# Splitting an output half product into two parts, spread over the heads of an attention step

## The edit

A half product is done in two parts of two row blocks of `w_out` (6 matmuls each), in order, into the same bank. Rows before row 10 that aren't spread have a part at each of the four heads of a step; the half products of rows 6 and 7 have their parts at the second and third head. The first half of those not spread gathers in the value bank of the step that it stands in, which is empty until that step's first value product at its fourth head; the second half stays in bank 0. So the half product waits for the bank to be emptied (`u_evac`), and the value product waits for VectorE's add (`out_added`). The add stands one head after the second part.

```diff
-        SPREAD = {(42, 0): (6, 0), (43, 0): (6, 1), (44, 0): (7, 0), (45, 0): (7, 1)}
+        SPREAD = {42: (6, 0), 43: (6, 1), 44: (7, 0), 45: (7, 1)}
         SPREAD_ROWS = (6, 7)
 
         def projected(t, h):
 
-            if (t, h) in SPREAD:
-                return SPREAD[t, h]
+            if t in SPREAD:
+                return (*SPREAD[t], h - 1) if h in (1, 2) else None
             m = row_at(t, 2)
-            return (m, h // 2) if h in (0, 2) and m is not None and m not in SPREAD_ROWS else None
+            return (m, h // 2, h % 2) if m is not None and m not in SPREAD_ROWS else None
+
+        def finished(t, h):
+
+            found = projected(t, h - 1) if h else projected(t - 1, HALF - 1)
+            return found[0:2] if found and found[2] else None
...
+        def shares_value_bank(m, hf):
+            return hf == 0 and m < TAIL and m not in SPREAD_ROWS
+
         def out_bank(m, hf):
+
+            if shares_value_bank(m, hf):
+                return value_bank(merge_step(m) + 2)
             return bank(5 if hf and m >= TAIL else 0)
...
                     if t >= 2:
                         pe.wait_ge(u_evac, t - 1)
+                    if row_at(t, 2) is not None and shares_value_bank(row_at(t, 2), 0):
+                        pe.wait_ge(out_added, 2 * row_at(t, 2) + 1)
...
-            def project_out(m, hf):
-                if hf == 0:
+            def project_out(m, hf, part):
+                if hf == 0 and part == 0:
                     pe.wait_ge(ylo_done, m + 1)
                     if m % TB == 0:
                         pe.wait_ge(zw_lo, 2 * HALF * (m // TB + 1))
-                if m > TAIL:
-                    pe.wait_ge(out_added, 2 * m - 1 + hf)
-                elif m == TAIL:
-                    pe.wait_ge(out_added, 2 * m)
-                    pe.wait_ge(masked, NHEAD)
-                elif m or hf:
-                    pe.wait_ge(out_added, 2 * m + hf)
-                for j in range(HALF):
+                if part == 0:
+                    if m > TAIL:
+                        pe.wait_ge(out_added, 2 * m - 1 + hf)
+                    elif m == TAIL:
+                        pe.wait_ge(out_added, 2 * m)
+                        pe.wait_ge(masked, NHEAD)
+                    elif shares_value_bank(m, hf):
+                        pe.wait_ge(u_evac, merge_step(m) + 1)
+                    elif m in SPREAD_ROWS:
+                        pe.wait_ge(out_added, 2 * m + hf)
+                    elif m:
+                        pe.wait_ge(out_added, 2 * m)
+                for j in (2 * part, 2 * part + 1):
...
-                last.then_inc(zo_done, 1)
+                if part:
+                    last.then_inc(zo_done, 1)
...
-                if projected(t, h - 1):
-                    add_rows(*projected(t, h - 1))
+                if finished(t, h):
+                    add_rows(*finished(t, h))
```

## The computation

```python
proj = rms_norm(x) @ w_in                       # q, k, v of 3 groups, 8 heads of 128; gate
for g, (window, dil) in enumerate(((128, 1), (512, 4), (2048, 16))):
    q, k = rotary(rms_norm(q_g)), rotary(rms_norm(k_g))
    o_g, lse_g = dilated_window_attention(q, k, v_g, dil, window // (2 * dil))
weights = softmax(stack(lse))                   # over the 3 groups
y = sum_g(weights_g * o_g) * silu(gate)
x = x + y @ w_out                               # y: 1024 x 1024, w_out: 1024 x 1024
```

## The kernel as it stood

| | before |
|---|---|
| median of 3 runs | 1693.97 us (1692.35 to 1694.02) |
| the profiled execution | 1692.24 us, span 1690.4 us |
| TensorE matmul busy | 1658.2 us (98%) |
| VectorE, ScalarE, GpSimd busy | 1137.7, 839.9, 272.5 us |
| TensorE busy, 1540 to 1600 us | 59.49 of 60 us |
| TensorE busy, 1600 to 1660 us | 56.01 of 60 us |
| VectorE busy, 1600 to 1660 us | 42.81 of 60 us |
| granted clock from 1300 us on | 1.00 |

### Profiler output for the unedited kernel

One profiled execution on the slowest core, in us unless ns is written; L12 is line 12 of the kernel. 1 busy time (PEld: TensorE's weight loads), 2 busy tenths in 40 slices (PEclk: granted clock), 3 DMA queues, 4 the chain that ended last, 5 costly groups with the idle time before them and its releaser, 6 DMA issues.

```text
span 1690.4 us, 23715 instructions
## 1 busy us (share of the span) xinstructions
PE 1658.2 (98%) x8256; PEld 1395.5 (83%) x8256; DVE 1137.7 (67%) x1961; ACT 839.9 (50%) x1948; POOL 272.5 (16%) x292
## 2 busy tenths in 40 slices
PE   6999999999999999999999999999999999999999
PEld 6888888778888787888888888888888889988877
DVE  5886677687985786586867356784468346656575
ACT  5443333442431463475655247573455277885453
POOL 2000000004321100141323013140023000005440
PEclk9999999999999999999999999999999999999999
DMA  6133333484520424232332524232334656766774
GB/s 189 51 124 117 127 106 100 162 311 150 174 73 28 145 100 152 97 124 92 110 119 82 174 68 138 94 120 88 117 119 157 216 175 226 233 215 216 246 262 156
DMA packets 146276, 243.12 MB, mean 144 GB/s; under 512 B 17264, under 2 KB 55152, under 8 KB 145136
## 3 DMA queue, kind: packets, MB, share of 16 engines
q1 hardware_dynamic: 141264, 224.31, 39.8%
q10 hardware_dynamic: 4896, 17.30, 2.8%
HBM read 161.75 MB, written 79.82 MB: 143 GB/s over the span
## 4 chain that ended last, share of the span: by engine, by line
PE 89%; DVE 5%; DMA 2%; ACT 2%; issue 2%; POOL 0%; SPq 0%; ACTq 0%; DVEq 0%
PE pair L1182 25%; PE pair L1184 25%; PE pair L1183 25%; PE pair L1497 4%; PE pair L1469 4%; PE pair L1427 3%; PE pair L1477 2%; DMA raw<-in_pool_w_in_dram 1%; DMA raw<-in_pool_w_group_dram 1%; PE pair L1203 1%; ACT w L2314 0%; DVE w L1707 0%; DMA xs<-in_x_dram 0%; DVE xs L1663 0%; DVE w L1657 0%
## 5 line engine op out<-in xcount | busy, mean ns | idle before, releaser
L1182 PE MATMUL pair<-w,turnh 128*128 128x512 f32 x640 | 249.1, 389 | 1.2 <-DVE turnl L1714 1.2
L1184 PE MATMUL pair<-w,turnl 128*128 128x512 f32 x640 | 249.0, 389 | 0.0
L1183 PE MATMUL pair<-w,turnh 128*128 128x512 f32 x640 | 249.0, 389 | 0.0
L1182 PE MATMUL pair<-w,hTh 128*128 128x512 f32 x544 | 213.8, 393 | 1.2 <-DVE xs L1663 0.8
L1184 PE MATMUL pair<-w,hTl 128*128 128x512 f32 x544 | 212.0, 390 | 0.0
L1183 PE MATMUL pair<-w,hTh 128*128 128x512 f32 x544 | 211.7, 389 | 0.0
L2573 ACT ACTIVATE both<-pair 128x512 f32<-128x512 f32 x160 | 94.2, 592 | 177.7 <-PE pair L1184 167.5
L2074 DVE TENSOR_TENSOR both<-pair,both 128x512 f32<-128x512 f32 x120 | 81.6, 687 | 111.7 <-PE pair L1184 111.3
L2584 ACT ACTIVATE dump<-both 128x128 f32<-128x128 f32 x384 | 119.3, 311 | 64.0 <-DVE both L2074 51.5
L1182 PEld LDWEIGHTS pair<-w,turnh 128*128 128x128 f32 x640 | 120.2, 188 | 26.4 <-DVE turnl L1714 1.6
L1184 PEld LDWEIGHTS pair<-w,turnl 128*128 128x128 f32 x640 | 120.2, 188 | 25.0
(11 more groups left out here) (239 smaller groups left out, 3836.3 us busy)
## 6 DMA issues: line engine op xcount, KB each, us to landing
part_spill<-both SPq DMA_DIRECT2D x160, 256.0 KB, 3.8
both<-part_spill SPq DMA_DIRECT2D x22, 1024.0 KB, 6.7
raw_z<-in_att_w_in_dram SPq DMA_DIRECT2D x20, 1024.0 KB, 5.2
raw<-in_pool_w_in_dram SPq DMA_DIRECT2D x32, 512.0 KB, 5.9
raw<-in_att_w_in_dram SPq DMA_DIRECT2D x10, 1024.0 KB, 6.3
raw_u<-in_att_w_in_dram SPq DMA_DIRECT2D x10, 1024.0 KB, 5.7
diff_spill<-ubuf SPq DMA_DIRECT2D x16, 512.0 KB, 2.6
stage<-gate_spill SPq DMA_DIRECT2D x16, 512.0 KB, 5.8
```

The lines of the kernel that those rows point to most:

```text
L1182: nc.tensor.matmul(out, lh, rh, start=first, stop=False, skip_group_check=onto)
L1183: nc.tensor.matmul(out, lh, rl, start=False, stop=False, skip_group_check=onto)
L1184: return nc.tensor.matmul(out, ll, rh, start=False, stop=last, skip_group_check=onto)
```

## Expected

TensorE was taken to bound the kernel, nearly packed in the last attention steps. Savings of 2 and 1 us less costs of 0.5 and 0.5 us gave 2 us less: 1691.8 us, range 1688.5 to 1695.5.

## Timing with the edit

Change in run time: +0.16%.

The changed kernel took 1695.80 us (median of 20 runs, 1693.30 to 1697.89), the kernel before beside it 1692.83 us (20 runs, 1691.43 to 1694.02). The ratio is 1.0016 with a 95% interval of 1.0010 to 1.0023: slower by 3 us, where 2 us less, 1691.8 us, had been forecast. The time lies just above the forecast range. In size the change stays within 0.2%, the case that the forecast gave 0.62, but its sign is the other one.

The account below looks back on a forecast made before the run.

Parts of the forecast that it names:

- the case that the forecast gave 0.62: Whole kernel: the time stays within 0.2% of the kernel before, chance 0.62.
- The step that failed: Spread steps: parts at two heads leave about 0.3 us of stall, saving 0.5 us in each of four steps, 2 us.
- the step it had read: Attention step with a whole half product at the first head (1617.99 to 1620.84) and three bare heads: 0.8 us softmax waiting.
- Its rule: Spread steps: stall comes from bare heads following each other; with two parts only two do, leaving about 0.3 us.
- the waits for the output bank: Last attention steps: the second bank removes TensorE's waits for VectorE's add, 0.6 us seen, perhaps 1 us in truth.
- The price of splitting itself: Split half products: more changes between kinds of matmul cost some 0.5 us.
- The key transposes: Third head: key transposes come 1.4 us earlier after the gated row's transposes, may wait for its low part, about 0.5 us.
- The other side of the forecast: Value product waits for its bank, key transposes for the low part: 6 us lost against 2 gained, 1698 us; slower 0.10.

## Looking back

### Why the prediction was wrong

**The main cause.** The change took TensorE's only long piece of work away from the moment at which VectorE is busy with something else. At the fourth head of steps 42 and 44 VectorE makes merge factors in a chain of small dependent operations and takes a low part of the output weights; until that is done no probabilities are copied. Before, a whole half product of 2.85 us at the next head covered it. The change also moved VectorE's add in front of this chain, which made the burst longer (3.7 us instead of 2.8 at the end of step 44). With two parts at the second and third head the burst meets two bare heads, and TensorE waits 1.44 and 2.84 us. The three steps 43 to 45 took 24.95 us instead of 20.60: about 3.0 us by the waits and 1.3 us by a lower clock behind them. With the half products of these three steps put back whole, and all other parts kept, the kernel took 1691.5 us instead of 1695.8, and from step 36 on the waits for the copy fell from 5.0 to 1.8 us. With only the spread rows split it took 1698.0 us, against 1692.8 before. That makes this loss the cause of the slower time. What isn't separated is the add's share in it: the kernel with the three steps whole had the add back in its old place as well.

**The step that failed.** The prediction said that two parts at two heads would leave 0.3 us of stall per spread step, 0.5 us less than the 0.8 us of the step it had read, and took 2 us off for four such steps. It read one step and multiplied. In that step VectorE's extra work lay beside the half product, and the low part and the chains at the ends of steps 42 and 44 were on no row that it rested on. Its rule (bare heads in a row are what costs) counted heads and left out what VectorE does in them. Steps 43 to 45 gave +4.35 us instead of about -1.5. In step 42, whose bare heads have no such burst beside them, the saving came: 0.75 us.

**The clock.** The prediction had no term for it. After the wait of 2.84 us the granted clock was 0.50, TensorE's 1.2 GHz level, and six matmuls took 2.58 us instead of 1.47. In the profile this adds some 1.3 us to the wait, part of the 4.35. A kernel with only the spread rows split had the same waits in its profile and a clock of 1.00, and there the steps 43 to 45 took 23.65 us. Over the runs the fall comes and goes. Of the changed kernel's 20 runs, four with a mean clock of 1.000 took 1693.3 to 1693.7 us, under 1 us more than the kernel before; ten with 0.999 took 1695.4 to 1697.3 and six with 0.998 took 1696.4 to 1697.9. So a large part of the 3 us in the median goes with the lower clock. How large isn't shown by the times alone, since a longer wait may come with both.

**The gain elsewhere was larger than forecast.** The prediction gave the steps outside the spread ones only the waits for the output bank, about 1 us, and said that little softmax stall was left there. Steps 40 and 41 became 1.55 us shorter and steps 46 and 47 1.50 us. There each head of 128 keys has a part beside it, and the parts alternate between two banks. The bank's share was larger than the visible waits. In step 41 of the kernel before, VectorE's add ended at 1594.58 and the half product began 0.68 us after its value product (1594.04), where the profile shows a wait of only 0.20; in the changed kernel it begins 0.15 us after it (1595.63 to 1595.78).

```profile
1593.90 0.68 DVE L2218 TENSOR_TENSOR both<-pair,both 128x512 f32<-128x512 f32 x1
...
1594.72 0.47 PE L1182 MATMUL pair<-w,hTh 128*128 128x512 f32 x1 [0.20 <-DVE both L2218]
```

How the 3.05 us divide between bank and softmax stall wasn't tested. With steps 43 to 45 whole, the kernel stood at 0.9993 of before (0.9984 to 1.0002), so that the gain and the remaining losses about cancel.

**The price of splitting itself** was put at 0.5 us, for more changes between kinds of matmul. The starts show next to none: the first two heads of step 37 took 5.70 us with a whole half product at the first (1550.79 to 1556.49 in the kernel before) and 5.63 us with a part at each (1551.84 to 1557.47).

**The key transposes** were priced at about 0.5 us over steps 36 to 39. The four steps grew by 1.43 us. The trace shows three waits of 0.25 to 0.34 us for the gated row's low part. The starts show more: from the part at the third head to the key transposes it is 1.77, 1.98, 1.88 and 1.88 us in the four steps, against 1.47 us where nothing is waited for, together 1.6 us. With the first four rows whole again the kernel took 1694.5 us, 1.3 us less. Mechanism right, size too small.

**The other side of the forecast.** Its slower case priced the value product's wait for its bank and the transposes' wait, 6 us in all. Together they were to give 1698 us. The time did go up, but not by that way: the value bank never showed a wait, and the transposes cost about 1.4 us. What did show was the other bank: the last half product of a step now ends with the step, its add stands behind the factor terms at the next step's first head, and where the next half product uses the same bank TensorE waits, 0.70 us in step 42 and 1.44 us in step 48. The end of attention, to which the prediction gave nothing, became 0.76 us longer. This is read from the trace; no kernel without it was run.

**What moving VectorE's chain showed.** In the changed kernel, moving both chains to where two parts stand took it from 1695.8 to 1694.1 us, 1.7 us back where 4 had been expected. In the kernel before the same move cost 4.7 us (1697.3 against 1692.6). That shows that what counts is which work of TensorE stands beside VectorE's chain, and neither place by itself. That the move gave back less than half is explained only from the trace: VectorE was already behind and its chain took 3.7 us beside GpSimd, longer than the two parts, so 2.20 us of waiting stayed. That no kernel was run with GpSimd's work out of the way leaves this part argued.

### What to carry to other kernels

Filler work on the bottleneck engine hides another engine's bursts, and in this kernel where it stood mattered more than how evenly it was spread. Before moving it, list what the helping engines do in every step that is touched, not in one, and look for the places at which a burst and a filler coincide now. Look also at what the change itself moves on the helping engines, here the add. A wait can cost twice, once as idle time and again as a lower clock behind it: here 3.0 and 1.3 us.

### What the runs showed of the hardware

VectorE operations of 128x8 with two SBUF inputs took 0.15 to 0.17 us alone and 0.96 to 1.19 us beside GpSimd's elementwise work. In the changed kernel one lasted from 1626.80 to 1627.80 while GpSimd's operation ran from 1626.74 to 1627.78; the copy out of PSUM stayed at 0.28 to 0.29 us all along. The Trainium skill, SBUF — State Buffer, section "SBUF: two separate sides", says that VectorE with two SBUF inputs and a GpSimd operation that reads SBUF take the shared port pair as an exclusive lock for the whole instruction. The trace agrees: the small operation ended 0.02 us after GpSimd's. A chain of such operations next to GpSimd took 3.6 and 3.7 us, where it took 1.2 us without (1612.59 to 1613.75 in the kernel with the chain one step later). No run took GpSimd's work away.

The granted clock fell to the 1.2 GHz level after a single wait of 2.84 us in a kernel that was otherwise nearly packed, and was back at 2.4 GHz some 3 us later. It also fell to 0.50 behind a wait of 2.45 us, in the kernel before with VectorE's chains one step later. A wait of 1.44 us in step 43 was followed by 1.00, and so was one of 2.83 us in the profiled run with only the spread rows split.
